# Modulation blocks: no turn behind a weight group without tiles, and one ride moved out of a fused projection

### Which function is being tuned?

```python
def nsa_compress(z, pe, w1, w2):          # keys/values of the second layer, folded by strides
    ...
def layer_cd(x, norm_g, w_in, ...):
    y = rms_norm(x, norm_g) @ w_in        # 2744 columns
    qc, kc, vc, ks, vs, kw, vw, gc, zc, cq, ckv, kr, zd = split_cols(y, CD_SPLITS)
    kc = nsa_compress(heads(kc, ...), c_cmp_pe[0], c_cmp_w1[0], c_cmp_w2[0])
    vc = nsa_compress(heads(vc, ...), c_cmp_pe[1], c_cmp_w1[1], c_cmp_w2[1])
    ...
    return x + mix @ w_out

def ada_mods(vec, w, b):                  # w: 1024 x 6144 for each of four layers
    m = jax.nn.silu(vec) @ w + b
    return [mi[..., None, :] for mi in jnp.split(m, N_MOD, axis=-1)]
...
    hl = modulate(rms_norm_2(x, norm1_g[i]), ml[0], ml[1])   # scale of the mixer
    x = x + ml[2] * yl
    x = x + ml[5] * sq_relu_mlp(modulate(rms_norm_2(x, norm2_g[i]), ml[3], ml[4]), mlp_w1[i], mlp_w2[i])
```

### What was edited?

A group without tiles no longer takes a turn, on TensorE and on VectorE. In the fused projection the block of columns 1536 to 2048 becomes one group without a ride (it was a group of one tile with a ride and a group of three). In `residual_halves` a group with a ride is split after two tiles, so that the ride's turn comes there. Since one block fewer has been made when the first modulated layer starts, the scales of its MLP (half 1) are made at the end of `at_o` and no longer in `prep`; the block left over rides in the joint MLP.

```diff
@@ residual_halves
-            return stage("project", groups=groups, sums_tile=groups[3][1][2], **kw)
+            sums_tile, parts = groups[3][1][2], []
+            for b, tiles, a in groups:
+
+                parts += [(b, tiles[0:2], a), (b, tiles[2:], None)] if a else [(b, tiles, None)]
+            return stage("project", groups=parts, sums_tile=sums_tile, **kw)
@@ the fused projection
         tiles = [t_tile(b, KD, P * j, P, H, S, "act", "silu", Z2[:, 1 + j]) for j in range(4)]
-        cd_group(b, tiles[0:1], True)
-        cd_group(b, tiles[1:])
+        cd_group(b, tiles)
@@ prep
-            stage("prep", layer=layer, needs=[(0, 0), (1, 0)] + ([(0, 1)] if with_ctx else [])
-                  + ([(1, 1)] if layer == 0 else []))
+            stage("prep", layer=layer, needs=[(0, 0)] + ([(1, 0)] if layer else []) + ([(0, 1)] if with_ctx else []))
@@ at_o
-        wide(dram["at_o"], at_out, rides=1)
+        wide(dram["at_o"], at_out, rides=1, steps=[("gains", 0, [(1, 0), (1, 1)])])
@@ project on TensorE, and the same on VectorE
                         for kind, job, i in t.after:
                             side[kind](job, i)
-                    ride(a)
+                    if tiles:
+                        ride(a)
```

### Where does the old version spend its time?

One profiled execution on the slowest core, in us unless ns is written; L12 is line 12 of the kernel. 1 busy time (PEld: TensorE's weight loads), 2 busy tenths in 40 slices (PEclk: granted clock), 3 DMA queues, 4 the chain that ended last, 5 costly groups with the idle time before them and its releaser, 6 DMA issues.

```text
span 4115.9 us, 42009 instructions
## 1 busy us (share of the span) xinstructions
PE 3968.0 (96%) x16604; PEld 2678.8 (65%) x16604; DVE 1756.9 (43%) x3123; ACT 931.2 (23%) x2130; POOL 505.6 (12%) x414
## 2 busy tenths in 40 slices
PE   9999989999999999999999899999999999999997
PEld 4358346544554556656545468888658888668886
DVE  2654454732574311112010465655574656224343
ACT  1142213621353211100010352011313101212020
POOL 1001000000000000000010332111342111111121
PEclk8999989999999999999999999999999999999999
DMA  3112323020100232322121313444112454112221
GB/s 127 62 42 85 115 82 114 1 76 21 44 1 10 71 122 83 111 94 96 68 72 41 97 32 123 165 174 131 63 41 80 151 179 143 67 57 87 82 82 41
DMA packets 226914, 343.03 MB, mean 83 GB/s; under 512 B 32225, under 2 KB 100353, under 8 KB 226689
## 3 DMA queue, kind: packets, MB, share of 16 engines
q1 hardware_dynamic: 202064, 322.44, 22.8%
q0 software_dynamic: 6816, 10.01, 1.2%
q10 hardware_dynamic: 17840, 7.91, 0.7%
HBM read 334.66 MB, written 4.06 MB: 82 GB/s over the span
## 4 chain that ended last, share of the span: by engine, by line
PE 73%; DVE 3%; POOL 1%; ACT 1%; issue 1%; DMA 0%; ACTq 0%; DVEq 0%; POOLq 0%
PE psum L1623 28%; PE psum L1395 28%; PE psum L1576 5%; PE psum L1580 3%; PE psum L1747 2%; PE psum L1694 2%; PE psum L1724 1%; PE psum L1492 1%; POOL arena L2758 1%; PE psum L1355 1%; DVE small L2578 1%; ACT arena L2064 1%; PE psum L1433 0%; PE psum L1422 0%; DVE psum L2574 0%
## 5 line engine op out<-in xcount | busy, mean ns | idle before, releaser
L1395 PE MATMUL psum<-H,ring 128*128 128x512 f32 (+1 forms) x3248 | 1160.4, 517 | 22.8 <-DMA ring<-in_cd_in 7.6
L1395 PEld LDWEIGHTS psum<-H,ring 128*128 128x128 f32 x3248 | 619.4, 192 | 541.4 <-issue 487.8
L1623 PE MATMUL psum<-arena,ring 128*128 128x256 f32 x1536 | 342.8, 380 | 2.8 <-ACT arena L1861 2.8
L2281 DVE SCALAR_TENSOR_TENSOR arena<-ring,cond,arena 128x512 f32<-128x512 f32 x448 | 320.5, 752 | 8.0
L1623 PEld LDWEIGHTS psum<-arena,ring 128*128 128x128 f32 x1536 | 290.4, 190 | 44.0 <-ACT arena L1861 5.3
L2715 POOL TENSOR_TENSOR ring<-ring 128x1024 f32<-128x1024 f32 x48 | 159.6, 3324 | 791.0 <-DVE arena L2128 791.0
L1623 PE MATMUL psum<-arena 128*128 128x256 f32 x1152 | 256.3, 379 | 0.4
L1623 PEld LDWEIGHTS psum<-arena 128*128 128x128 f32 x1152 | 218.6, 190 | 30.3 <-ACT arena L1866 0.7
L2578 DVE TENSOR_REDUCE small<-psum 128x1 f32<-128x512 f32 (+7 forms) x352 | 186.8, 565 | 115.9 <-PE psum L1706 50.3
L1576 PE MATMUL psum<-arena,ring 128*128 128x512 f32 x512 | 225.5, 593 | 0.2 <-issue 0.2
L2264 DVE TENSOR_TENSOR mods<-psum,vec 128x4 f32<-128x4 f32 (+1 forms) x48 | 7.7, 160 | 480.3 <-PE psum L1355 479.4
(11 more groups left out here) (230 smaller groups left out, 4667.2 us busy)
## 6 DMA issues: line engine op xcount, KB each, us to landing
ring<-in_mlp_w SPq DMA_DIRECT2D x64, 2048.0 KB, 8.8
ring<-in_ada_w SPq DMA_DIRECT2D x48, 2048.0 KB, 8.0
ring<-in_na_qkv SPq DMA_DIRECT2D x6, 2048.0 KB, 7.8
ring<-in_ab_in SPq DMA_DIRECT2D x5, 2048.0 KB, 7.8
ring<-in_cd_in SPq DMA_DIRECT2D x4, 2048.0 KB, 7.9
ring<-in_pw SPq DMA_DIRECT2D x8, 1024.0 KB, 6.9
ring<-in_at_qkv SPq DMA_DIRECT2D x3, 2048.0 KB, 8.5
ring<-in_ab_out SPq DMA_DIRECT2D x2, 2048.0 KB, 8.2
```

Source lines behind the costliest of these rows:

```text
L1395: last = nc.tensor.matmul(out, lhs, rhs, start=(k == 0), stop=(k == len(t.pairs) - 1))
L1623: last = nc.tensor.matmul(bank(at, HALF, HALF * m), w[:, i, P * m:P * m + P], x[:, i, :], start=(opens and m == 0 and i == 0), stop=(i == ...
L2281: ins = nc.vector.scalar_tensor_tensor(partial[:, v, :], w[:, k, :], cond[:, k, v:v + 1], partial[:, v, :], ALU.mult, ALU.add)
```

### What were the times without the change?

| what | value |
|---|---|
| time, median of 3 runs | 4119.92 us (4116.33 to 4126.5) |
| the profiled execution's own time | 4117.78 us |
| span of the profiled execution | 4115.9 us |
| TensorE busy | 3968.0 us (96%) |
| VectorE busy | 1756.9 us (43%) |
| granted TensorE clock, mean | 0.979 of full speed |
| chain that ended last, TensorE's share | 73% |

### Did it help?

New time over old: 1.0027, so close to no change.

| what | before | after |
|---|---|---|
| time, median of 20 runs each | 4119.16 us (4109.5 to 4128.82) | 4131.98 us (4121.46 to 4139.77) |
| ratio, 95% interval | | 1.0027 (1.0018 to 1.0036) |
| the profiled execution's own time, and its span | 4117.78, 4115.9 us | 4136.24, 4134.3 us |
| TensorE busy | 3968.0 us | 3978.1 us |
| granted TensorE clock, mean | 0.979 | 0.975 |

The kernel became slower by 0.27% by the ratio, which is 11.1 us; the two medians differ by 12.8 us. The two spans differ by more, 18.4 us, but 6.7 us of that arose ahead of any changed code: the output projection of the first layer starts at 331.19 us before and at 337.91 us after, with a granted clock of 0.96 and 0.94 up to there.

The account below looks back on a forecast made before the run. The prediction took TensorE, 96% busy, to set the time almost everywhere. Its terms 4.3 + 1.5 + 1.84 made about 7 us slower, under 0.2%: 4127 us, range 4116 to 4137.

Parts of the forecast that it names:

- The stall behind the groups without tiles: Second layer's projection: TensorE still idles until about 603 us, 18 us turning into one wait for a DMA; gain about 0.
- The later turns of the stage: Second layer's projection: the turns after the stall only take each other's places.
- The new wait: First layer's output projection: TensorE asks for VectorE's sums near 345.2, they end near 349.5; some 4.3 us lost.
- The fall of the clock behind this wait: First layer's output projection: TensorE's clock falls after idling for VectorE's sums, adding 1.5 us.
- The moved scales: Scales made at another place were said to lie beside other waits; nothing was added to the sum for them.
- The extra products in the joint MLP: The block leaving the fused stage rides in the joint MLP, where TensorE is full: 1.84 us for 16 products.
- The strongest way to a slower end: Second layer's projection: unbroken 18 us idling keeps the clock low through four tiles, some 14 us more: 4141 us.

### Why was the prediction nearly right on the causes and low on the size?

The forecast was a slowdown of about 7 us, to 4127 us; the kernel took 4131.98 us as against 4119.16, 12.8 us more between the medians and 11.1 us by the ratio of 1.0027. The main cause of the measured outcome is the ride moved up in the first layer's output projection: TensorE asks for VectorE's sums two tiles behind the start of the ride instead of four, stands still 4.14 us, and then works at half its clock for about 9 us. That stretch grew from 40.29 to 48.91 us, 8.6 us. With this one edit undone the kernel took 4120.84 us (ratio 1.0007, 0.9997 to 1.0017); with this edit alone in the kernel before it took 4127.08 us (1.0018, 1.0008 to 1.0028).

- **The stall behind the groups without tiles, said to stay whole: right.** It was 10.33 + 3.57 + 4.13 = 18.03 us and is one wait of 18.05 us. The next weights go into the ring slot that the modulation block frees when VectorE's sums end; skipping the turn moves neither the end of the sums nor the issue of the load, which both come 12.2 us behind the start of the small products ahead of the stall, before and after. With that ride moved to the next group with tiles, so that these weights get a slot freed by TensorE's last tile, they were issued 0.04 us behind that tile, the wait fell to 4.49 us and the time to 4118.44 us (1.0000, 0.9991 to 1.0009), which shows the slot as its cause. The later turns of the stage, said to take each other's places, did: from the small products ahead of the stall to the same later product the stage takes 50.46 us before and after.
- **The new wait, said to be 4.3 us: 4.14 us, right.** With the ride behind one tile or three it was 0.32 and 7.60 us, about a tile of 3.5 us less or more.
- **The fall of the clock behind this wait, put at 1.5 us: mis-sized.** It cost 1.7 us in the 16 tiny products (3.57 instead of 1.84 us) and 2.6 us in the tiles behind, 4.4 us together. The estimate took the loss of one tile behind another wait and left out that the first thing behind this wait is the products themselves; the stall in the first trace had already shown them at 3.57 us.
- **The moved scales, said to lie beside other waits: wrong, by 1.3 us.** In the norm ahead of the joint MLP TensorE waits 1.74 us instead of 1.39 for VectorE and then does a product at a granted clock of 0.50 in 2.08 us instead of 1.12. All five traces that make the scales there show 1.74 or 1.75 and 2.07 or 2.08 us, and all three that make them earlier 1.39 and 1.12 or 1.13. The same product in the next layer's norm took 2.07 or 2.08 us in the five and 1.13, 1.61 and 1.62 us in the three, up to 0.95 us more that the sum below leaves out. Those five traces also share the extra ride in the joint MLP; whether the scales alone bring the later VectorE and the slow product was not tried, and the cause stays open.
- **The extra products in the joint MLP, put at 1.84 us: right,** 18.64 us of them instead of 16.80.
- **The strongest way to a slower end, a clock that stays low through four tiles behind the unbroken stall, did not come:** the first tile took 8.52 us as against 8.53 before, and the next 7.09. In the other traces the first tile took up to 9.79 us behind a stall in two pieces and up to 10.17 behind one in one piece, where the second tile, behind the small products, took 8.73 as well: a few us at most, not 14. The 14 us did not follow from its own condition either, as four tiles of 7 us at half the clock would lose some 28.

So two terms of the sum failed: 1.5 us for the clock behind the new wait should have been 4.4, and nothing for the moved scales should have been 1.3. With these the sum is 11.7 us instead of 7.6.

### What carries over to other kernels?

A wait taken off an engine gives time back only if whatever comes next is already there: follow the next operand to the event that frees its buffer, and if that is the same event as the wait's, the stall merely changes its releaser. Starting work earlier on one engine helps only if the other engine does not ask for its result earlier still; here the ask moved up four tiles and the start two, and the difference of two tiles, 7.0 us, less the 2.7 us by which the sums used to be ready early, is the new wait of about 4 us. The two changes that gave time back, the ride behind four tiles again and the ride moved off the next weights' slot, were not run together. Behind a wait on TensorE count the slower clock on everything up to the rise, small products first.

### What did the runs show of the hardware?

A wait of 4.14 us cost 8.6 us in all: behind it the granted clock was 0.50 over 356.1 to 359.5 us and 0.52 over the next 5.5 us, and 1.00 from 365.0. In two other traces the same wait cost 8.4 and 7.7 us. Behind a wait of 7.60 us the cost was 12.0 us (52.33 - 40.29). So 3.6 to 4.5 us came on top of these waits. Behind a wait of only 0.32 us it was still 2.0 us: the 16 small products ran at a granted clock of 1.00, and then it was 0.55 over 351.4 to 355.0 us. The same products without a wait, behind full work, were followed by 1.00 (360.6 to 367.6 us in the kernel before).

A short wait does not tell by its length which clock follows: in the norm ahead of the joint MLP the product ran at 0.50 of the clock behind 1.74 us and at 1.00 behind 1.39, but in the norm of the next layer it took 1.13 us before (at 1.00) and 2.08 after (at 0.50), behind 1.39 us both times:

```profile
2081.70 1.13 PE L1669 MATMUL psum<-sd_rstd,mean_d 128*128 128x512 f32 x2 [1.39 <-DVE sd_rstd L2363]
```

```profile
2098.82 2.08 PE L1672 MATMUL psum<-sd_rstd,mean_d 128*128 128x512 f32 x2 [1.39 <-DVE sd_rstd L2367]
```

The same kernel's time follows its mean granted clock from run to run: of the 20 runs after, the fastest took 4121.46 us at 0.980 and the slowest 4139.77 us at 0.974. The trace with the split alone in the kernel before took 4122.16 us where the median of its runs is 4127.08; 230 us of its second layer, from about the start of attention, ran at a granted clock of 0.98 as against 0.95 before, as these windows of TensorE show, with the split alone and then before:

```profile
692.00:922.00 230.00, 216.03 (x1292) 0.98 0.12 42
```

```profile
680.00:910.00 230.00, 216.52 (x1281) 0.95 0.12 42
```

The 20 runs after lie 18 us apart, so a difference of two single spans under about 10 us says little here; two stretches of the same work say more: the first layer's output projection without the split took 40.29 us in all three traces that have it so.
